# x and the weights of v and k in one tensor, loaded by two transfers

### What does this kernel compute?

```python
h = rms_norm(x, norm_pre[i])
proj = jnp.einsum('bsd,de->bse', h, w_in[i])
xa, b_gate, c_gate, z_a, q, k, v, z_b, g_a, g_b = jnp.split(proj, SPLIT_POINTS, axis=-1)
u_a = b_gate * causal_depthwise_conv(c_gate * xa, conv_w[i]) * jax.nn.silu(z_a)
y_a = jnp.einsum('bsc,cd->bsd', u_a, w_proj_a[i])
u_b = sliding_window_attention_with_sinks(q, k, v, sinks[i]) * jax.nn.silu(z_b)
y_b = jnp.einsum('bsc,cd->bsd', u_b, w_proj_b[i])
merged = jax.nn.sigmoid(g_a) * y_a + jax.nn.sigmoid(g_b) * y_b
out = jnp.einsum('bsd,de->bse', merged, w_out[i])
x = x + rms_norm(out, norm_post[i])
```

### What was edited?

x (turned, 320 tokens by 1024 channels) and pieces 0 and 1 lie in one tensor `head` in two parts. Each part has four tiles of x and one piece: 9216 bytes per partition, 1.18 MB. Both are loaded into `stage`, and the splits of pieces 0 and 1 read them from there, still in halves. Before, x came in five transfers, alternating with the halves of pieces 0 and 1, and piece 2 came in two halves too; it is now loaded whole. The halo rows go to the buffer `gates` instead of the end of `stage`. The post-norm vector now lies at the end of `stage`, where piece 1 was, and its transfer waits until the lower part of piece 1 is ready.

```diff
@@ -47,8 +47,11 @@
 PIECE = 1024
 RAW, RING = 5, 8
 
-HALVED = 3
-X_PARTS = [(0, 1), (1, 2)] + [(k, k + 2) for k in range(2, KT, 2)]
+HALVED = 2
+X_PARTS = HALVED
+X_TILES = KT // X_PARTS
+X_WIDTH = X_TILES * TH
+PART = X_WIDTH + PIECE
 
 ROWS_BEFORE = 5
 WARM = 10
@@ -163,7 +166,7 @@
     def dram(name, shape, kind="ExternalInput"):
         return nc.dram_tensor(name, shape, f32, kind=kind).ap()
 
-    x_turned = dram("x_turned", [KT // 2, P, 2, TH])
+    head = dram("head", [X_PARTS, P, PART])
     x_own = dram("x_own", [NT, P, D])
     x_halo = dram("x_halo", [HALO, D])
     pieces = dram("pieces", [NPIECES, P, PIECE])
@@ -197,10 +200,17 @@
     gate_b = sb("gate_b", [P, KT, T])
     y = gate_b[:, :, :].rearrange("p k n -> p (k n)").rearrange("p (t d) -> p t d", t=NT)
 
-    stage = sb("stage", [P, KT * TH + D])
-    xt = stage[:, 0:KT * TH].rearrange("p (k n) -> p k n", k=KT)
+    stage = sb("stage", [P, X_PARTS * PART])
+
+    def xt(k):
+        at = k // X_TILES * PART + k % X_TILES * TH
+        return stage[:, at:at + TH]
+
+    def half_raw(p, h):
+        at = p * PART + X_WIDTH + h * PIECE // 2
+        return stage[:, at:at + PIECE // 2]
+
     v_turned, k_normed = stage[:, 0:TH], stage[:, TH:2 * TH]
-    halo_rows = stage[0:HALO, KT * TH:]
     xa_s = stage[:, 0:4 * TC].rearrange("p (k n) -> p k n", k=4)
     cx = stage[:, 4 * TC:8 * TC].rearrange("p (k n) -> p k n", k=4)
     conv = stage[:, 8 * TC:8 * TC + 4 * T].rearrange("p (k n) -> p k n", k=4)
@@ -209,8 +219,9 @@
 
     gates = sb("gates", [P, 4, T])
     tanh_wide = gates[:, :, :].rearrange("p k n -> p (k n)").rearrange("p (t n) -> p t n", t=NT)
+    halo_rows = gates[0:HALO, :, :].rearrange("p k n -> p (k n)")
     x_rows = sb("x_rows", [P, NT, D])
-    gpost = sb("gpost", [P, D])
+    gpost = stage[:, X_PARTS * PART - D:]
     consts = sb("consts", [P, KT + CW * KT + PAIRS + 1])
     gpre = consts[:, 0:KT]
     taps = consts[:, KT:KT + CW * KT].rearrange("p (w k) -> p w k", w=CW)
@@ -232,9 +243,8 @@
     bank = ctx.enter_context(nc.psum_tensor("bank", [P, 8, WIDE], f32))
 
     raw_loaded = [sem(f"raw_loaded{n}") for n in range(RAW)]
-    half_loaded = [sem(f"half_loaded{n}") for n in range(2 * HALVED)]
     half_hi_ready, half_lo_ready = sem("half_hi_ready"), sem("half_lo_ready")
-    x_loaded = [sem(f"x_loaded{n}") for n in range(len(X_PARTS))]
+    head_loaded = [sem(f"head_loaded{n}") for n in range(X_PARTS)]
     rows_loaded = [sem(f"rows_loaded{n}") for n in range(len(BLOCKS))]
     consts_loaded, gpost_loaded = map(sem, ("consts_loaded", "gpost_loaded"))
     pool_set, ident_ready, twin_ready, nsink_ready = map(sem, ("pool_set", "ident_ready", "twin_ready", "nsink_ready"))
@@ -312,23 +322,14 @@
 
         @block.sync
         def _(sp):
-            def load_half(p, h):
-                sp.dma_start(w_raw[:, p, halves[h]], pieces[p][:, halves[h]]).then_inc(half_loaded[2 * p + h], 16)
-
             def load(p):
 
                 if p >= RAW:
                     sp.wait_ge(wlo_ready, p - RAW + 1)
                 sp.dma_start(w_raw[:, p % RAW, :], pieces[p]).then_inc(raw_loaded[p % RAW], 16)
 
-            for n, (begin, end) in enumerate(X_PARTS):
-                tiles = slice(begin % 2, begin % 2 + end - begin)
-                sp.dma_start(xt[:, begin:end, :], x_turned[begin // 2][:, tiles, :]).then_inc(x_loaded[n], 16)
-                if begin % 2 == 0:
-                    load_half(begin // 4, begin // 2 % 2)
-            for p in range(2, HALVED):
-                load_half(p, 0)
-                load_half(p, 1)
+            for n in range(X_PARTS):
+                sp.dma_start(stage[:, n * PART:(n + 1) * PART], head[n]).then_inc(head_loaded[n], 16)
             for p in range(HALVED, ROWS_BEFORE):
                 load(p)
             for t in range(NT):
@@ -337,6 +338,8 @@
             for p in range(ROWS_BEFORE, NPIECES):
                 load(p)
                 if p == 2 * RING:
+
+                    sp.wait_ge(wlo_ready, HALVED)
                     sp.dma_start(gpost[:, :], norm_post.to_broadcast([P, D])).then_inc(gpost_loaded, 16)
             for n, (t, begin, end) in enumerate(STORED_PARTS):
 
@@ -549,8 +552,8 @@
 
             def split_half_hi(p, h):
 
-                act.wait_ge(half_loaded[2 * p + h], 16)
-                A.activation(w_hi[:, p, halves[h]], w_raw[:, p, halves[h]], ACT.Copy).then_inc((half_hi_ready, whi_ready)[h], 1)
+                act.wait_ge(head_loaded[p], 16)
+                A.activation(w_hi[:, p, halves[h]], half_raw(p, h), ACT.Copy).then_inc((half_hi_ready, whi_ready)[h], 1)
 
             def split_hi(p):
                 if p < HALVED:
@@ -673,8 +676,8 @@
             act.wait_ge(consts_loaded, 16)
             for k in range(KT):
 
-                act.wait_ge(x_loaded[max(n for n, (begin, _) in enumerate(X_PARTS) if begin <= k)], 16)
-                A.activation(h_hi[:, k, :], xt[:, k, :], ACT.Copy, scale=gpre[:, k:k + 1]).then_inc(hhi_ready, 1)
+                act.wait_ge(head_loaded[k // X_TILES], 16)
+                A.activation(h_hi[:, k, :], xt(k), ACT.Copy, scale=gpre[:, k:k + 1]).then_inc(hhi_ready, 1)
                 if k % 2 == 0:
                     split_half_hi(k // 4, k // 2 % 2)
             for p in HI_BESIDE[-1]:
@@ -747,7 +750,7 @@
             def split_half_lo(p, h):
 
                 dve.wait_ge((half_hi_ready, whi_ready)[h], p + 1)
-                V.tensor_tensor(w_lo[:, p, halves[h]], w_raw[:, p, halves[h]], f(w_hi[:, p, halves[h]]),
+                V.tensor_tensor(w_lo[:, p, halves[h]], half_raw(p, h), f(w_hi[:, p, halves[h]]),
                                 ALU.subtract).then_inc((half_lo_ready, wlo_ready)[h], 1)
 
             def split_lo(p):
@@ -941,7 +944,7 @@
             for k in range(KT):
 
                 dve.wait_ge(hhi_ready, k + 1)
-                V.scalar_tensor_tensor(h_lo[:, k, :], xt[:, k, :], gpre[:, k:k + 1], f(h_hi[:, k, :]), ALU.mult,
+                V.scalar_tensor_tensor(h_lo[:, k, :], xt(k), gpre[:, k:k + 1], f(h_hi[:, k, :]), ALU.mult,
                                        ALU.subtract).then_inc(hlo_ready, 1)
                 if k % 2 == 0:
                     split_half_lo(k // 4, k // 2 % 2)
@@ -1093,9 +1096,10 @@
     for core in range(CORES):
 
         mask = np.full((P, 1), NEG if core == 0 else 0.0, np.float32)
-        own = padded[core * T:core * T + TH].T.reshape(KT // 2, 2, P, TH).transpose(0, 2, 1, 3)
+        own = padded[core * T:core * T + TH].T.reshape(X_PARTS, X_TILES, P, TH).transpose(0, 2, 1, 3)
+        own = own.reshape(X_PARTS, P, X_WIDTH)
         maps.append({
-            "x_turned": np.ascontiguousarray(own),
+            "head": np.ascontiguousarray(np.concatenate([own, pieces[:HALVED]], axis=2)),
             "x_halo": np.ascontiguousarray(padded[core * T:core * T + HALO]),
             "x_own": np.ascontiguousarray(x[core * T:(core + 1) * T].reshape(NT, P, D)),
             "pieces": pieces,
```

### What did one profiled run look like?

How to read it: one execution, slowest core, us unless ns; L and a number is a source line. 1 busy time by engine, 2 the same in 40 slices (tenths; PEclk the granted TensorE clock), 3 DMA queues, 4 the chain that set the end, 5 groups by cost and what they waited for, 6 DMA issues and landing times.

```text
span 291.7 us, 5483 instructions; the slowest of 8 cores (287.8 to 291.7 us)
## 1 busy us (share of the span) xinstructions
PE 277.4 (95%) x1866; PEld 257.0 (88%) x1866; DVE 194.6 (67%) x274; ACT 166.0 (57%) x296; POOL 3.1 (1%) x12
## 2 busy tenths in 40 slices
PE   6588999999999899999999999999999999999992
PEld 5488999999999899999999988888888888888891
DVE  1563988869967856878778566594883664479142
ACT  3567967367466518748555779659753615526020
POOL 1001000000000000000000000000000000000000
PEclk9999999999999999999999999999999999999998
DMA  6999759836626633744844252655673557523011
GB/s 137 267 326 328 219 207 266 306 117 212 221 75 223 207 112 84 242 146 147 271 162 146 92 188 84 215 166 161 252 234 128 182 184 253 176 88 130 0 73 72
DMA packets 15370, 51.74 MB, mean 177 GB/s; under 512 B 1840, under 2 KB 2096, under 8 KB 15344
## 3 DMA queue, kind: packets, MB, share of 16 engines
q1 hardware_dynamic: 15200, 51.39, 55.2%
q10 hardware_dynamic: 144, 0.02, 0.0%
HBM read 50.35 MB, written 1.05 MB: 176 GB/s over the span
## 4 chain that ended last, share of the span: by engine, by line
PE 87%; DMA 5%; SPq 4%; issue 1%; ACT 1%; DVE 1%; POOL 0%; DVEq 0%; POOLq 0%; ACTq 0%
PE bank L353 83%; DMA stage<-x_halo 5%; SPq L316 2%; PE bank L419 1%; PE bank L431 1%; SPq L326 1%; PE bank L456 1%; SPq L322 1%; ACT stage L616 0%; SPq L335 0%; ACT w_hi L564 0%; POOL x_rstd L1043 0%; PE bank L464 0%; DVE x_rows L1025 0%; DVE pt_lo L796 0%
## 5 line engine op out<-in xcount | busy, mean ns | idle before, releaser
L760 DVE TENSOR_TENSOR w_lo<-w_raw,w_hi 128x1024 fp32r<-128x1024 f32 x87 | 104.4, 1220 | 31.3 <-ACT w_hi L564 31.1
L353 PE MATMUL bank<-h_hi,w_hi 128*128 128x256 f32 (+2 forms) x400 | 114.4, 286 | 4.6 <-DVE w_lo L750 4.6
L353 PE MATMUL bank<-h_hi,w_lo 128*128 128x256 f32 (+2 forms) x400 | 113.4, 284 | 0.0
L353 PE MATMUL bank<-h_lo,w_hi 128*128 128x256 f32 (+2 forms) x400 | 113.4, 284 | 0.0
L564 ACT ACTIVATE w_hi<-w_raw 128x1024 fp32r<-128x1024 f32 x87 | 87.4, 1049 | 13.6 <-PE bank L353 8.8
L353 PEld LDWEIGHTS bank<-h_hi,w_hi 128*128 128x128 f32 x400 | 76.2, 190 | 5.9 <-issue 5.9
L353 PEld LDWEIGHTS bank<-h_lo,w_hi 128*128 128x128 f32 x400 | 76.2, 191 | 0.0
L353 PEld LDWEIGHTS bank<-h_hi,w_lo 128*128 128x128 f32 x400 | 76.2, 190 | 0.0
L353 PE MATMUL bank<-w_hi,ua_hi 128*128 128x512 f32 (+1 forms) x72 | 26.6, 370 | 0.0
L353 PE MATMUL bank<-w_hi,ua_lo 128*128 128x512 f32 (+1 forms) x72 | 26.4, 366 | 0.0
L353 PE MATMUL bank<-w_lo,ua_hi 128*128 128x512 f32 (+1 forms) x72 | 26.4, 366 | 0.0
(11 more groups left out here) (102 smaller groups left out, 288.7 us busy)
## 6 DMA issues: line engine op xcount, KB each, us to landing
w_raw<-pieces SPq DMA_DIRECT2D x87, 512.0 KB, 4.2
w_raw<-pieces SPq DMA_DIRECT2D x6, 256.0 KB, 8.9
x_rows<-x_own SPq DMA_DIRECT2D x2, 512.0 KB, 12.8
out<-x_rows SPq DMA_DIRECT2D x4, 256.0 KB, 2.1
stage<-x_turned SPq DMA_DIRECT2D x3, 320.0 KB, 8.7
gpost<-norm_post SPq DMA_DIRECT2D x1, 512.0 KB, 6.5
stage<-x_turned SPq DMA_DIRECT2D x2, 160.0 KB, 4.2
stage<-x_halo SPq DMA_DIRECT2D x1, 256.0 KB, 14.0
```

The costliest lines, as they stand in the source:

```text
L353: mm = nc.tensor.matmul(dst, s, v, start=first and n == 0, stop=last and n == 2)
L760: V.tensor_tensor(w_lo[:, p % RING, :], w_raw[:, p % RAW, :], f(w_hi[:, p % RING, :]), ALU.subtract).then_inc(wlo_ready, 1)
```

### What were the times without the change?

| what | before |
|---|---|
| median time (3 runs) | 293.02 us |
| profiled execution, its own time | 293.12 us |
| span of its slowest core | 291.7 us |
| spans of the 8 cores | 287.8 to 291.7 us |
| PE busy | 277.4 us (95%) |
| DVE busy | 194.6 us (67%) |
| ACT busy | 166.0 us (57%) |
| DMA, mean over the span | 177 GB/s |

### What was predicted before the run?

TensorE, busy for 95% of the span, was taken to set the time. The 2.4 us won at v/k plus part of 0.9 us, less an unstated amount for the clock, gave 2.1 us: 290.9 us, range 289.2 to 293.3 us.

### What happened to the run time?

The kernel now needs 1.0% more time.

The kernel became slower: 1.0105 times the time before, 95% interval 1.0078 to 1.0133. Two runs took 295.77 and 296.41 us, against a median of 293.03 us before (four runs, 293.0 to 293.1). Two further runs, 309.95 and 310.65 us, had two cores of one die at a granted clock near 0.9 for the whole run and are left out, here and wherever later kernels had such runs. The profiled execution took 295.77 us; the spans of its cores are 291.5 to 294.1 us, before 287.8 to 291.7 us.

The account below looks back on a forecast made before the run.

Parts of the forecast that it names:

- TensorE begins near 9.4 us: At the kernel's start: with two splits and one subtraction behind the first large transfer, TensorE begins then, not at 7.76 us.
- The landing of the first transfer: At the kernel's start: the first 1.18 MB transfer, at some 330 GB/s from near 2.2 us, lands near 7.3 us.
- The way from landing to first matmul: At the start of v and k: two splits and one subtraction lie between 7.3 us and 9.4 us.
- The last v/k quarter starts near 14.9 us: At the end of the v/k matmuls: their last quarter starts then instead of at 17.32 us, 2.4 us won.
- the gaps of 1.91, 0.97 and 0.51 us: TensorE's idle gaps early in the kernel before; the prediction claimed that they shrink.
- The halo rows land 3 to 4 us earlier and release the gain: Ahead of the spreading matmuls: halo rows land earlier, releasing the 2.4 us won plus part of a 0.9 us lack.
- The better rate: In the early loads: long rows reach 350 to 400 GB/s, short ones about 210; halo rows wait for about 6.3 MB.
- The clock: TensorE before v and k: a new gap of about 2.8 us may lower its clock; an unstated amount was subtracted.
- Its way to slower: At the start: transfers at 210 GB/s, first landing at 8.8 us, clock falling in a 4 us gap, 294.5 us; slower 0.15.

### Why was the prediction wrong?

**The measured outcome and its main cause.** The change was forecast to save 2.1 us (290.9 us, 289.2 to 293.3 us) and cost about 3 us. The main cause is that the first large transfer landed late, so that TensorE sat idle for 7 us on the slowest core between its warming matmuls and the first real one, was at its lower clock behind that gap and did the first 9 to 21 matmuls at half speed, 0.267 us apart instead of 0.145 us. With nothing but more warming matmuls (34 instead of 10), so that the gap was 2.2 us or less on every core, the kernel took 293.94 and 294.40 us, where the changed kernel took 296.83 us or more and the original 292.91 us or more (median 293.28 us) on the same chip. By the lowest runs three quarters of the loss was gone. No kernel that was run was faster than the original. The Trainium skill, "TensorE: Matmul & The Clock Gate", section "What's actually happening", says that the clock is passed at half rate when the engine is idle and released by activity. By that rule, these traces agree: on the slowest core granted clock 0.50 and spacing 0.267 us behind the gap, then, after 15 matmuls, 1.00 and 0.145 us.

**The sum, on the slowest core of each profile.** The first matmul came 5.8 us later (7.76 us, then 13.53 us), which is all in the landings: the constants and the first large transfer landed at 9.97 and 9.8 us, where the constants, the first tile of x and the first half of a piece had landed at 4.2, 4.1 and 4.9 us, and the 3.6 us from there to the first matmul did not change. Against that, all gaps between it and the spreading matmuls are gone: that stretch was 21.0 us and holds 15.9 us of matmuls at the full clock, so 5.1 us of waits were saved. The lower clock adds 1.8 us (17.7 us where 15.9 us would do). 5.8 - 5.1 + 1.8 = 2.5 us, and the span grew by 2.4 us. Without the clock, the trade of an early start with gaps for a late start without them costs 0.7 us by this sum; with the 34 warming matmuls the loss measured 0.9 us by the medians.

**"TensorE begins near 9.4 us": the step that failed first.** It came at 13.5 us, for two reasons:

- The landing of the first transfer was put at 7.3 us, with 330 GB/s for its 1.18 MB from 2.2 us on. That working does not come out: it gives 5.8 us, and no term is named for the other 1.5 us. The transfer landed at 9.8 us on the slowest core (7.9 to 10.2 us on the eight). That core moved about 250 GB/s between 2 and 10 us, not 330: some 2.0 MB, of which only 1.18 MB was the first transfer and the rest was for those behind it. With the transfers behind held back until it had landed, it took 1.4 us less in the mean of the cores of one run. With four parts of half the size the first landed 4.3 to 6.9 us after its issue instead of 6.9 to 9.6 us.
- The way from landing to first matmul was put at 2.1 us, two splits and one subtraction. It took 3.8 us. ScalarE's table load (1.28 us) was left out of the sum. It is no cost of the change: in the original kernel it ran from 4.33 to 5.61 us, behind the landing of the constants (4.2 us), when the first tile of x had landed too (4.1 us). It is a cost that the trace before showed and the forecast left out. With the table loaded early in the changed kernel, the way was 2.5 us; whether the original would gain by it was not run. The Trainium skill, "ScalarE: Activation LUTs", section "What ACT_TABLE_LOAD costs", gives 1283 ns for the load; the trace has 1.28 us.

**"The last v/k quarter starts near 14.9 us."** It started near 20.7 us (3.4 us later than before, not 2.4 us sooner). That the gaps of 1.91, 0.97 and 0.51 us would shrink was right, they went altogether; the start swallowed more than they gave.

**"The halo rows land 3 to 4 us earlier and release the gain."** They landed 1.5 us earlier (24.6 us, before 26.1 us). The better rate did not come: from 2.2 us to their landing the core moved 290 GB/s, before 277. Their norm was ready at 27.1 us, so even with TensorE on time the spreading matmuls could not have started before about 27.2 us (an estimate from this trace), 1.5 us sooner than before and less than the forecast gain of 2.1 us. As it was, TensorE came to them at 31.25 us: the wait for the norm, 0.8 us before, was gone only because TensorE itself came late. Where the halo rows were stored, and where the post-norm vector lies, shows in no wait of the trace.

**The clock.** The prediction named the mechanism and weighed it too little. It put the gap at 2.8 us and took off an unnamed part of its gain for it; the gap was 7 us and the price 1.8 us (2.0 us in the mean of eight cores, the changed kernel with 10 and with 34 warming matmuls). It said that a gap of 1.91 us had done no harm; that held for the slowest core, but in the same profile the first real matmuls of another core were at half speed behind 0.94 us of idle time. Its way to slower, 294.5 us with a landing at 8.8 us and a fallen clock, is what happened, with a later landing and a longer gap. It was given 15%.

**What did not cause the loss.** The small constants landed 5.8 us later than before (9.97 us after 4.2 us), and the chain of waits names them. Put first in the queue they landed 1.8 to 2.5 us after their issue, and the kernel took 1.0102 times the original time, in no measurable way better: the first large transfer had landed within 0.2 us of them, and the table load waits for whichever is last.

### What carries over to other kernels?

Merging the first loads of a kernel into large ones delays its first work until the whole of the first has landed; price that with the rate that this stretch of the trace shows and with everything that then stands behind the landing, one-time work such as a table load included. A late start can cost twice if TensorE has been warmed and then sits idle: look at the spacing of the first matmuls after it, and let the warming last until the data are there. Load ScalarE's table in the waiting time, whatever the transfers do. Where the chain of waits names one transfer, look for another that lands at the same moment before you move it.

### What did the runs show of the hardware that was not expected?

- In the kernel with 26 warming matmuls and that with these and the constants first, cores with 1.5 to 2.2 us idle kept the full clock (15.9 to 16.1 us for the 120 matmuls) and those with 2.5 to 4.0 us had it lost (17.2 to 18.7 us). Near 2.4 us both occurred: 15.90 us on one core and 17.44 us on another. With 10 warming matmuls, in the original kernel, one core was slow behind 0.94 us and another kept the full clock behind 2.69 us, so these lengths are no rule.
- Much later there is a second such place. Near 100 us TensorE waits for the lower part of the attention weights, on most cores for 1.2 us. On four cores in these profiles the wait is 1.9 us, and on each of them the clock falls; on four others it is 1.6 to 1.7 us and the clock stays. Core 7 of the changed kernel, run again later (timeline, then windows of TensorE alone: window, its length, busy time, granted clock, DMA share, GB/s):

```profile
104.46 0.52 PE L356 MATMUL bank<-pt_hi,v_hi 128*128 128x256 f32 x1 [1.92 <-DVE pt_lo L799]
```

```profile
104.00:106.00 2.00, 1.54 (x7) 0.62 0.90 299
106.00:108.00 2.00, 2.00 (x12) 0.52 0.56 188
108.00:110.00 2.00, 2.00 (x19) 1.00 0.63 221
```

  From the spreading matmuls to the end that core took 265.2 us; cores without the fall took 262.4 to 263.5 us. This is why its span was 297.7 us where the other seven were at most 294.3 us. It was also seen on one core of the kernel with 26 warming matmuls and on two of that with four parts (cores 2 and 5, its slowest), and in no other profile. What makes the wait longer on one core is open.
- In the one run with the transfers behind it held back, the first large transfer took 6.0 to 6.5 us on odd cores and 7.1 to 7.7 us on even ones. Nothing in the kernel differs between them; the cause is open.
